# Sums over channels on TensorE: one product over 128 tokens, or two over 64 each

## The diff under test

Each product over 128 tokens becomes two, each with the squares of 64 tokens stationary; the first writes PSUM partitions 0 to 63 (the lower half of the output columns of TensorE), the second partitions 64 to 127. The moving operand is the same for both. All six places that sum over channels call the new helper.

```diff
--- before.py
+++ after.py
@@ -1724,11 +1724,18 @@
                 for _ in range(n):
                     mm(ps[bank][:, P:2 * P], ident, ident, start=True, stop=True)
 
+            def token_sums(bank, at, sq, tokens, by, width=1, rows=P, **flags):
+
+
+                for e in range(2):
+                    last = mm(bank[64 * e:64 * e + 64, at:at + width], sq[0:rows, tokens + 64 * e:tokens + 64 * e + 64], by, **flags)
+                return last
+
             def norm_stats(name, sq):
 
                 pe.wait_ge(sem("folded"), list(FOLDED).index(name) + 1)
                 for s in range(2):
-                    last = mm(ps[7][:, s:s + 1], sq[:, 0, s * P:(s + 1) * P], mean_col(MEAN_D), start=True, stop=True)
+                    last = token_sums(ps[7], s, sq[:, 0, :], s * P, mean_col(MEAN_D), start=True, stop=True)
                 last.then_inc(sem("norm_stats"), 1)
 
             def norm_bc(name):
@@ -1847,7 +1854,7 @@
                     pe.wait_ge(sem(f"o_sq{g}"), 2)
                 h, t = divmod(n, 2)
                 c = 2 * (4 * g + h) + t
-                last = mm(ps[7][:, c:c + 1], sqo[g][:, h, t * P:(t + 1) * P], mean_col(MEAN_HEAD), start=True, stop=True)
+                last = token_sums(ps[7], c, sqo[g][:, h, :], t * P, mean_col(MEAN_HEAD), start=True, stop=True)
                 if c == 15:
                     last.then_inc(sem("norm_stats"), 1)
 
@@ -2083,7 +2090,7 @@
                 pe.wait_ge(sem("norm_bcs"), before("bcs", "n5") + 1)
                 for which, t, c in ((MEAN_CQ, 0, 0), (MEAN_CKV, 6, 2)):
                     for s in range(2):
-                        last = mm(ps[7][:, c + s:c + s + 1], sqc[:, t, s * P:(s + 1) * P], mean_col(which), start=True, stop=True)
+                        last = token_sums(ps[7], c + s, sqc[:, t, :], s * P, mean_col(which), start=True, stop=True)
                 last.then_inc(sem("norm_stats"), 1)
 
             def latent_bc():
@@ -2105,8 +2112,8 @@
                     return
                 s, j = n // 4, 4 * half + n % 4
                 c = 2 * j
-                last = mm(ps[7][:, 16 * s:16 * s + 16], sqA[:, j, s * P:(s + 1) * P], cst_s[:, C_Z64 + 16 - c:C_Z64 + 32 - c],
-                          start=i == 0, stop=j == 7, skip_group_check=True)
+                last = token_sums(ps[7], 16 * s, sqA[:, j, :], s * P, cst_s[:, C_Z64 + 16 - c:C_Z64 + 32 - c], width=16,
+                                  start=i == 0, stop=j == 7, skip_group_check=True)
                 if (half, n) == (1, 7):
                     last.then_inc(sem("sa_stats"), 1)
 
@@ -2200,7 +2207,7 @@
                 last.then_inc(sem("head_pv"), 1)
 
             def head_stats(at, sq, h, s):
-                return mm(ps[7][:, at:at + 1], sq[0:96, h, s * P:(s + 1) * P], cst_s[0:96, C_Z96 + 16:C_Z96 + 17], start=True, stop=True)
+                return token_sums(ps[7], at, sq[:, h, :], s * P, cst_s[0:96, C_Z96 + 16:C_Z96 + 17], rows=96, start=True, stop=True)
 
             def keys_stats(i):
 
@@ -2210,8 +2217,8 @@
                     pe.wait_ge(sem("kr_sq"), 1)
                 for n in (2 * i, 2 * i + 1):
                     s, h = divmod(n, HEADS)
-                    last = mm(ps[KEYS_BANK][:, n:n + 1], sqk[0:96, h, s * P:(s + 1) * P], cst_s[0:96, C_Z96 + 16:C_Z96 + 17],
-                              start=True, stop=True, skip_group_check=True)
+                    last = token_sums(ps[KEYS_BANK], n, sqk[:, h, :], s * P, cst_s[0:96, C_Z96 + 16:C_Z96 + 17], rows=96,
+                                      start=True, stop=True, skip_group_check=True)
                 if i == 7:
                     last.then_inc(sem("sk_stats"), 1)
```

## The program it belongs to

```python
def rms_norm_2(x, g):
    xf = x.astype(jnp.float32)
    y = xf * lax.rsqrt(jnp.mean(xf * xf, axis=-1, keepdims=True) + EPS)
    return (y * g.astype(jnp.float32)).astype(x.dtype)
...
        qa = rms_norm_2(qa.reshape(b, s, N_HEADS_A, HEAD_DIM_A), qnorm_a_g)
        ka = rms_norm_2(ka.reshape(b, s, N_HEADS_A, HEAD_DIM_A), knorm_a_g)
```

## Where the time went without the edit

| | before |
|---|---|
| median of 3 runs | 856.59 us (856.45 to 857.29) |
| profiled execution | 856.04 us, span 854.3 us |
| TensorE products (PE) | 845.0 us busy, 99% of the span |
| TensorE weight loads (PEld) | 785.9 us, 92% |
| VectorE (DVE) | 602.7 us, 71% |
| ScalarE (ACT) | 461.3 us, 54% |
| GpSimd (POOL) | 93.2 us, 11% |
| chain that ended last | PE 83%, DVE 2%, ACT 1% |
| granted TensorE clock | 1.0 of full speed |

### Profiler output for the unedited kernel

One profiled execution on the slowest core, in us unless ns is written; L12 is line 12 of the kernel. 1 busy time (PEld: TensorE's weight loads), 2 busy tenths in 40 slices (PEclk: granted clock), 3 DMA queues, 4 the chain that ended last, 5 costly groups with the idle time before them and its releaser, 6 DMA issues.

```text
span 854.3 us, 14691 instructions
## 1 busy us (share of the span) xinstructions
PE 845.0 (99%) x6376; PEld 785.9 (92%) x6376; DVE 602.7 (71%) x761; ACT 461.3 (54%) x573; POOL 93.2 (11%) x71
## 2 busy tenths in 40 slices
PE   9999999999999999999999999999999999999998
PEld 8999988999999898888888799998998999999997
DVE  6967995884866586666666787778778775566554
ACT  7578764654344475445444574476566654444441
POOL 1002450661000000000000000000441000000000
PEclk9999999999999999999999999999999999999999
DMA  8745433442454555555555554544221555555451
GB/s 326 256 150 181 142 130 141 149 149 99 161 183 163 201 165 188 190 197 195 177 181 191 194 199 164 189 148 148 100 99 51 195 188 169 188 199 189 169 184 50
DMA packets 21264, 143.88 MB, mean 168 GB/s; under 512 B 2594, under 2 KB 2610, under 8 KB 4688
## 3 DMA queue, kind: packets, MB, share of 16 engines
q1 hardware_dynamic: 20016, 139.47, 47.1%
q0 software_dynamic: 1040, 3.43, 1.2%
q10 hardware_dynamic: 144, 0.04, 0.0%
HBM read 141.87 MB, written 1.06 MB: 167 GB/s over the span
## 4 chain that ended last, share of the span: by engine, by line
PE 83%; DVE 2%; ACT 1%; issue 0%; POOL 0%; DVEq 0%; ACTq 0%
PE ps L2009 14%; PE ps L1641 13%; PE ps L1643 12%; PE ps L1642 12%; PE ps L2010 7%; PE ps L1903 2%; PE ps L1905 2%; PE ps L1904 2%; PE ps L1787 1%; PE ps L1707 1%; PE ps L1713 1%; PE ps L1710 1%; PE ps L1667 1%; PE ps L1668 1%; PE ps L1672 1%; PE ps L1918 1%
## 5 line engine op out<-in xcount | busy, mean ns | idle before, releaser
L906 DVE TENSOR_TENSOR wlo<-raw,whi 128x2048 fp32r<-128x2048 f32 x129 | 297.3, 2307 | 73.8 <-ACT whi L451 72.4
L1641 PE MATMUL ps<-xx,whi 128*128 128x256 f32 x1144 | 330.5, 289 | 0.4 <-DVE wlo L906 0.4
L1642 PE MATMUL ps<-xx,whi 128*128 128x256 f32 x1144 | 324.1, 283 | 0.0
L1643 PE MATMUL ps<-xx,wlo 128*128 128x256 f32 x1144 | 324.0, 283 | 0.0
L451 ACT ACTIVATE whi<-raw 128x2048 fp32r<-128x2048 f32 x129 | 246.2, 1911 | 120.2 <-DMA raw<-w 120.2
L1641 PEld LDWEIGHTS ps<-xx,whi 128*128 128x128 f32 x1144 | 219.1, 192 | 3.5 <-issue 1.5
L1642 PEld LDWEIGHTS ps<-xx,whi 128*128 128x128 f32 x1144 | 219.3, 192 | 0.2
L1643 PEld LDWEIGHTS ps<-xx,wlo 128*128 128x128 f32 x1144 | 219.1, 192 | 0.0
L2009 PE MATMUL ps<-xx,whi 128*128 128x512 f32 x512 | 180.8, 397 | 0.0
L2010 PE MATMUL ps<-xx,wlo 128*128 128x256 f32 x512 | 143.8, 281 | 0.0
L2009 PEld LDWEIGHTS ps<-xx,whi 128*128 128x128 f32 x512 | 96.2, 188 | 22.5 <-issue 0.4
(11 more groups left out here) (275 smaller groups left out, 1002.5 us busy)
## 6 DMA issues: line engine op xcount, KB each, us to landing
raw<-w SPq DMA_DIRECT2D x129, 1024.0 KB, 4.9
raw<-w SPq DMA_DIRECT2D x4, 512.0 KB, 8.1
x<-xT SPq DMA_DIRECT2D x2, 512.0 KB, 6.1
work<-bias_scratch POOLq DMA_DIRECT2D x1, 1024.0 KB, 8.1
out<-x SPq DMA_DIRECT2D x4, 256.0 KB, 2.3
work<-lnr POOLq DMA_DIRECT2D x1, 512.0 KB, 3.6
work<-sgw POOLq DMA_DIRECT2D x1, 512.0 KB, 4.4
lvl_s<-lvl POOLq DMA_DIRECT2D x1, 448.0 KB, 4.8
```

The source lines that it names most:

```text
L906: V.tensor_tensor(wlo[:, slot, :], raw[:, slot, :], whi[:, slot, :].bitcast(F32), ALU.subtract)\
L1641: mm(out, hi, xh[:, tile, :], start=start, stop=False, skip_group_check=skip)
L1642: mm(out, hi, xl[:, tile, :], start=False, stop=False, skip_group_check=skip)
L1643: return mm(out, wlo[:, slot, at:at + width], xh[:, tile, :], start=False, stop=stop, skip_group_check=skip)
```

## On the chip

Change in run time: +0.8%.

| | before | after |
|---|---|---|
| median | 856.59 us (856.45 to 857.29, 5 runs) | 862.79 us (862.50 to 866.50, 5 runs) |
| profiled execution's span | 854.3 us | 861.0 us |
| TensorE products, busy | 845.0 us | 852.3 us |
| records of products | 6,376 | 6,528 |
| VectorE, ScalarE busy | 602.7, 461.3 us | 602.0, 461.5 us |

The kernel became slower: ratio 1.008, 95% interval 1.0064 to 1.0097. Four of the five runs after lie between 862.5 and 862.83 us and one at 866.5, which widens the interval. The medians differ by 6.2 us.

What follows compares the result with a forecast made beforehand. The prediction took TensorE to bound the kernel: 5.1 us more at lone sums, 0.9 more at places of two and 0.5 less at places of four make 5.5 us slower, 862.0 us, range 858.4 to 866.5.

Steps and rivals of the forecast that it cites:

- TensorE bounds the kernel and the cost goes whole into the time: Wherever the change acts: TensorE busy 845.0 of 854.3 us, never idle in stretches with sums; the other engines have slack.
- A full sum costs 0.23 us alone, nearly all of it weight loading: Lone sum behind L1643: 0.47 us to the second product after it, against 0.24 for two undisturbed spacings; no stall going in.
- A lone pair costs 0.39 us: Two halves between wide products: 0.21 + about 0.20 + 0.22 - 0.24 = 0.39 us, 0.16 more than now.
- a block of sixteen products: Existing 64-column products at L1787: 32 records in 1.08 us, 34 ns each, so about 0.135 us for a pair.
- The 32 lone places cost 0.16 us each, 5.1 us: Sums alone between wide products, in head norms and dilated attention: 5.1 us more in all.
- A place of two costs 0.075 us more, 0.9 us in all: 12 places with two sums: the second saves 0.085 us, leaving 0.075 more each, 0.9 us.
- Places of four give back 0.5 us: 5 places with four sums: 0.1 us less each, 0.5 us less in all.
- The rival, a price that belongs to the older block of half products and not to the width: Fence belongs to L1787's blocks; lone pairs take 0.135 us, 6.5 us saved, 850.1 us; faster given 0.12.
- The sum of 5.5 us: Net slowdown forecast over all 76 sums at 49 places: 5.1 and 0.9 us more, 0.5 us less.

## Afterwards

### Why the prediction was right

**The main cause.** TensorE pays a price for each place in its queue where products of half width stand between products of full width, 0.285 us by the straight line through the measured places of one and of eight pairs (a place of two fits it). About 0.20 of it is on the way in: the weight load of the first half starts 0.32 us after the load ahead of it, where loads of full width start 0.12 apart, and so only together with its own product. The rest is ahead of the next full load, which starts 0.21 us after a pair's first load, where four records at 29 ns would take 0.12. Two halves in place of one full sum save 0.105 us (0.117 against 0.22), so at the 32 places with a single sum the change loses 0.18 to 0.20 us each. In the traces those places brought 6.02 us, and the medians rose by 6.2 us. With those 32 sums alone put back to full width the kernel took 857.3 us; with every sum halved but the 32 gathered into 4 places of eight it took 854.8 us, and the same gathering at full width took 856.3 us. The half products are the same 152 in the changed kernel (862.8 us) and in the gathered one, so their number is not the cause, only how often TensorE goes between the widths.

The Trainium skill, TensorEngine Tiling (Array Packing), section Key Properties, says that changing the tiling mode drains TensorE, while different tiles can load and multiply in parallel. The traces fit both: from a full product to the first half it is 0.20 us instead of 0.12, and halves that follow each other take 29 ns a record, where a full one takes 110 (half of that, an estimate for halves that come one after the other, would be 55). By its record, though, the last full product ends at 209.08, behind the start of the first half at 209.00, so no record shows the engine empty.

**TensorE bounds the kernel and the cost goes whole into the time: right.** VectorE and ScalarE were busy for the same time as before, within 0.7 us, and the last product of L1641 (one of the three of each weight tile) starts 6.75 us later, with a span 6.7 us longer.

**A full sum costs 0.23 us alone, nearly all of it weight loading: right.** Eight in a row took 1.78 us, 0.22 each, and the two loads of a lone sum take 0.22 until the next load starts.

**A lone pair costs 0.39 us (0.21 in, 0.20 for records and emptying, 0.22 out, less 0.24): right as a sum, wrong in its last step.** The head norms show 0.20 + 0.22 + 0.22 - 0.24 = 0.40. But the 0.22 us from the first to the second full product behind the halves, which the forecast took as a sign that half width is fenced off, is 0.21 behind a full sum too. It did no harm, because the 0.23 us of the full sum contains it as well. The 0.20 between was 0.135 for four records, read from a block of sixteen products, and some 0.065 for the emptying that no row gave; that it came near the measured 0.22 is partly luck.

**The 32 lone places cost 0.16 us each, 5.1 us: the term that was mis-sized most.** The product-by-product shift is 0.18 at the head norms (2.87 / 16) and 0.20 in dilated attention (3.15 / 16), together 6.02 us. The forecast took nothing from the 512-column neighbours of dilated attention.

**A place of two costs 0.075 us more, 0.9 us in all: the size right, the sum somewhat too high.** Eleven of the twelve places cost 0.07 to 0.09. Two errors cancel in that size: the first sum's extra was put at 0.16 and is 0.18, and the second's saving was put at 0.085, where the forecast's own 0.23 and 0.135 give 0.095 and the runs 0.105. The twelfth place stands directly ahead of products that were of half width already and gave back 0.12, so the twelve brought 0.7 us. **Places of four give back 0.5 us: right within 0.1**, 0.46 at the four places of the queries and 0.14 at the one of the latents.

**The rival, a price that belongs to the older block of half products and not to the width: wrong.** It would have given 850.1 us. The lone pairs start 0.20 us behind the full product ahead, as that block does (0.21), and each costs 0.40 us in place of 0.135.

The sum of 5.5 us was 0.7 too low: 0.9 too little for the lone places and some 0.3 too much at the others, where 0.4 net was forecast and about 0.1 came. What inside TensorE makes the 0.285 us is not shown by any run; that it empties on the way is read from the starts of loads and products alone.

### What to carry to other kernels

Halving the output columns of small float32 products like these (1 moving column) pays only in runs. By the lines measured here, n sums in one place cost 0.285 + 0.117 n us as pairs of halves and 0.22 n at full width: one or two lose, three about break even (no run has three), and eight were measured at 1.22 against 1.78 us. Look, before such a change, at what stands on both sides of each product in the queue, and read the price from the distance between the starts of the full-width products around it, compared with the same distances before the change. The share of busy time hides it, 99% before and after. If halves must be used, gather them first, or put them beside products that are of half width already, as at the one place of the keys that gave back 0.12 us.

### What the runs showed of the hardware

A single half product between wide ones costs as much as a pair, 0.42 us: 0.65 us from wide product to wide product with 2 records between and 0.66 with 4. It is 0.65 for the halves that write the lower partitions and for those that write the upper.

The clock can fall in such a stretch too. In the kernel with 24 places in a row, one behind every 512-column product, 16 of them with one half product and 8 with a pair, the records still showed TensorE as good as always busy (5.94 of 6.00 us), yet the granted clock fell to 1.2 GHz for about 20 us, in each of four runs, and took some 8.0 us more. Ahead of the fall the engine had run some 5 us with one wide product every 0.65 us. In the changed kernel it stayed at full speed (granted clock 1.00 from 560 to 590 us). There the pairs stood in two groups of eight at the same distances, with three plain distances between the groups. The first group lasted 5.2 us, about as long as the stretch ahead of the fall, so what made the clock fall in the one and not in the other is not shown. At 1.2 GHz the distance was 1.06 us and not twice 0.65, so part of it does not follow the clock.
